# Mixture-of-experts block: all weight chunks of 128-slot blocks in rounded and low parts, four of twelve split by GpSimd

## The chip, the cores and the metric

One core of one Trainium2 chip runs the kernel. The metric is the device time of one execution in microseconds, the median of several runs. The engines are TensorE (PE), VectorE (DVE), ScalarE (ACT), GpSimd (POOL) and SyncE (SP), which issues the loads of weights.

## What is computed

One layer of a streaming encoder for 512 tokens of width 1024 in float32. The first half (window attention, a gated linear recurrence, their merge) is not touched by the change, and is left out here. The second half routes each token to 4 of 32 experts; each expert is a clamped gated unit of two matrix products:

```python
logits = (xf @ w_router + b_router).astype(jnp.float32)
top_val, top_idx = lax.top_k(logits, TOP_K)          # 4 of 32
...
gu = xb @ w_e1[e] + b_e1[e]                          # 1024 -> 2048
gate = jnp.minimum(gu[:, :D_EXPERT], SWIGLU_LIMIT)
up = jnp.clip(gu[:, D_EXPERT:], -SWIGLU_LIMIT, SWIGLU_LIMIT)
act = (up + 1) * (gate * jax.nn.sigmoid(SWIGLU_ALPHA * gate))
return act @ w_e2[e] + b_e2[e]                       # 1024 -> 1024
...
y = jnp.einsum('tkd,tk->td', yrows[dest_by_assign], top_w.astype(yrows.dtype))
```

## The kernel before

**Blocks and turns.** Each expert is one block of rows: 17 of the 32 blocks have 128 slots (kind "A"), 15 have 64 (kind "B"), and tokens that don't fit go to overflow blocks of 128 slots, of which this input has one. The expert stage is a chain of turns. A turn does the up product (w_e1) of its own block and then the down product (w_e2) of the block before. After an opening (the up product of block 0, then the turns `first` and `second`) a loop runs 14 pairs of turns: `odd` has a 128-slot up product and a 64-slot down product, `even` a 64-slot up product and a 128-slot down product. The turns `last`, `overflow` and `finish` close it.

**Chunks.** A block's weights are twelve chunks of 128 x 2048 floats, 1 MB each: chunks 0 to 7 are w_e1, 8 to 11 are w_e2. Each has a buffer `raw[i]` of its own; SyncE loads the next block's chunk into it once TensorE has used the present one (`chunk_used`).

**Rounded and low parts.** A chunk is used as the sum of two parts in the type fp32r. ScalarE rounds it into one of four buffers `hi` (`hi_w`, line 1087), and VectorE subtracts that from the chunk, in place, which gives `lo` (`lo_w`, line 1682; `lo[i]` lies where `raw[i]` lay). `hi_done` counts the roundings, `split_done` the subtractions, and TensorE waits for the latter (`ready`, line 2145). The four buffers `hi` are taken in turn; the next use waits until TensorE has used the chunk four splits back (`slot_free`). The activations are split likewise, by `hi_x`, `lo_x`, `hi_a` and `lo_a`. In a 128-slot block TensorE then does three passes per chunk (rounded x with rounded w, rounded x with low w, low x with rounded w), 12 matmuls of 512 columns; in a 64-slot block two passes, as its stationary operand holds both parts of x in its 128 columns, and its halves are added later by `fold_up` and `fold_y` through the tile `low`.

**Full-precision chunks.** In 128-slot blocks the chunks 3 and 7 (up) and 9 and 11 (down) are not split (`NATIVE_UP`, `NATIVE_DOWN`, line 153): TensorE multiplies the raw chunk with an unsplit copy of the activations (`x32`, `a32`) in float32, in one pass of 4 matmuls, which the profile records as 8. They take no `hi` buffer, no rounding and no subtraction.

**Order of the work.** It is written out by hand for each engine: `turn_a_up` and `turn_b_up` of ScalarE (lines 1131 and 1150) and of VectorE (lines 1723 and 1742), `turn_up` and `turn_down` of TensorE (2173 and 2189), `iteration` of GpSimd (801). GpSimd gathers a block's rows (`gather`, line 774), scatters the finished rows (`scatter`, 788) and frees their buffer (`freed`, 783); ahead of each it does a one-element add, a tick (line 753). VectorE does the GLU steps (`glu_clip` 1709, `glu_out` 1715) between its subtractions. In `turn_b_up` ScalarE copies half of the finished up product to `low` (`up_low`, 1117) for TensorE's fold (line 2163), when up chunk 7 has been used.

Of the kernel before, what the change touches and what calls it, by code (L numbers as in the profile page):

```python
# [13 lines left out]
ALU = mybir.AluOpType  # L14
ACT = mybir.ActivationFunctionType
# [7 lines left out]
P = 128  # L23
# [27 lines left out]
MS = 12  # L51
# [101 lines left out]
NATIVE_UP, NATIVE_DOWN = (3, 7), (9, 11)  # L153


def split_chunks(up, down):

    ups = [] if up is None else [i for i in range(M1) if up == "B" or i not in NATIVE_UP]
    downs = [] if down is None else [i for i in range(M1, MS) if down == "B" or i not in NATIVE_DOWN]
    return ups + downs  # L160


class Turn:


    def __init__(self, b, up, down, splits, slot0, earlier, place=0):
        self.b, self.up, self.down, self.splits, self.slot0 = b, up, down, splits, slot0
        self.chunks = split_chunks(up, down)
        self.place = place
        self.line = earlier[-HS:] + [i - place for i in self.chunks]  # L170

    def split(self, i):

        return self.splits(1, self.chunks.index(i) + 1)
# [11 lines left out]
    def loaded(self, i):  # L186

        return self.b(1, 1 if i < M1 else 0)


def moe_turns():

    def back(up, down):
        return [i - MS for i in split_chunks(up, down)]

    zero = [i - M1 for i in split_chunks("A", None)]
    n0, n1, n2 = len(zero), len(split_chunks("A", "A")), len(split_chunks("B", "A"))
    pair = len(split_chunks("A", "B")) + n2
    at = W_MIX + n0

    def first(b=None):
        return Turn(At(1), "A", "A", At(at), n0 % HS, zero)

    def second(b=None):
        return Turn(At(2), "B", "A", At(at + n1), (n0 + n1) % HS, back("A", "A"))

    start = n0 + n1 + n2
    assert pair % HS == 0 and n1 % HS == 0

    def odd(j):  # L210
        return Turn(At(3, j, 2), "A", "B", Lin(W_MIX + start, j, pair), start % HS, back("B", "A"))

    def even(j):
        return Turn(At(4, j, 2), "B", "A", Lin(W_MIX + start + pair - n2, j, pair), (start + pair - n2) % HS, back("A", "B"))

    end = start + N_PAIRS * pair
    over = end + pair - n2

    def last():
        return Turn(At(LAST), "A", "B", At(W_MIX + end), end % HS, back("B", "A"))  # L220

    def overflow(t):
        earlier = [-4, -3, -2, -1]
        return Turn(At(NE, t), "A", "A", Lin(W_MIX + over, t, n1), over % HS, earlier)

    def finish(n):
        return Turn(At(NE, n), None, "A", Lin(W_MIX + over, n, n1), over % HS, [-4, -3, -2, -1], M1)

    return first, second, odd, even, last, overflow, finish


# [30 lines left out]
def hybrid_block(nc, a, out):  # L262
    with ExitStack() as ctx:
# [157 lines left out]
        split_done = sem("split_done")  # L421
        chunk_used = sem("chunk_used")
# [281 lines left out]
        def _(pool):  # L704
# [105 lines left out]
            b = At(LAST)  # L810
            iteration(b, CAP_A)
# [3 lines left out]
            with pool.Fori(0, N_OVER) as t:  # L815
                with pool.If(n_over > t):
                    b = At(NE, t)
# [8 lines left out]
        def _(act):  # L826
# [241 lines left out]
            zero = [i for i in range(M1) if i not in NATIVE_UP]  # L1068
# [25 lines left out]
            def hi_x(b, kind):  # L1094

                act.wait_ge(xT_ps, b(1, 2))
                if kind == "B":
                    s.activation(x_b[:, :, 0:CAP_B], turned[:, :, 0:CAP_B], ACT.Copy).then_inc(xT_hi, 1)
                else:
                    s.activation(x32[:, :, :], turned_g[:, :, 3, :], ACT.Copy)  # L1100
                    s.activation(x_a[:, :, :, 0:P], turned_g[:, :, 0:3, :], ACT.Copy).then_inc(xT_hi, 1)

            def hi_a(b, kind):

                act.wait_ge(aT_ps, b(1, 0))
                if kind == "B":
                    s.activation(a_b[:, :, 0:CAP_B], turned[:, :, 0:CAP_B], ACT.Copy).then_inc(aT_hi, 1)
                else:
                    s.activation(a32[:, :, :, :], turned_g[:, :, 2:4, :], ACT.Copy)
                    s.activation(a_a[:, :, :, 0:P], turned_g[:, :, 0:2, :], ACT.Copy).then_inc(aT_hi, 1)  # L1110
# [20 lines left out]
            def turn_a_up(u, x_late=False, next_x="B", y=True):  # L1131

                hi_w(u, 0, 1, 2, 4, 5, 6)
                hi_a(u.b, u.down)
                hi_w(u, 8)
                if y:
                    act.wait_ge(chunk_used, u.b(MS, UP0))
                    y_copy(u.b, 2, CAP_A)
                rest = [i for i in u.chunks if i > 8]
                if not x_late:  # L1140
                    hi_w(u, rest[0])
                    hi_x(u.b, next_x)
                    rest = rest[1:]
                hi_w(u, *rest)
                act.wait_ge(chunk_used, u.used(M1 - 1))
                sigmoid(u, CAP_A)
                if x_late:
                    hi_x(u.b, next_x)

            def turn_b_up(u, nb, y_kind="B"):  # L1150
# [14 lines left out]
                hi_w(u, 8)  # L1165
                hi_x(u.b, "A")
                hi_w(u, 10)
# [42 lines left out]
        def _(dve):  # L1210
# [379 lines left out]
            zero = [i for i in range(M1) if i not in NATIVE_UP]  # L1590
# [47 lines left out]
            for q in range(0, TOPK * TT, half):  # L1638
# [23 lines left out]
            v.tensor_tensor(x_a[:, :, :, P:2 * P], ps[:, 6:8, :].rearrange("p g (t n) -> p g t n", n=P)[:, :, 0:3, :],  # L1662
                            x_a[:, :, :, 0:P].bitcast(F32), ALU.subtract).then_inc(xT_done, 1)
# [18 lines left out]
            def lo_w(u, *chunks):  # L1682

                for i in chunks:
                    dve.wait_ge(hi_done, u.split(i))
                    v.tensor_tensor(lo[i][:, :], raw[i][:, :], hi[u.slot(i)][:, :].bitcast(F32), ALU.subtract).then_inc(split_done, 1)  # L1686

            def lo_x(b, kind):

                dve.wait_ge(xT_hi, b(1, 2))  # L1690
                if kind == "B":
                    v.tensor_tensor(x_b[:, :, CAP_B:P], turned[:, :, 0:CAP_B], x_b[:, :, 0:CAP_B].bitcast(F32), ALU.subtract).then_inc(xT_done, 1)
                else:
                    v.tensor_tensor(x_a[:, :, :, P:2 * P], turned_g[:, :, 0:3, :], x_a[:, :, :, 0:P].bitcast(F32), ALU.subtract).then_inc(xT_done, 1)

            def lo_a(b, kind):
# [4 lines left out]
                else:  # L1701
                    v.tensor_tensor(a_a[:, :, :, P:2 * P], turned_g[:, :, 0:2, :], a_a[:, :, :, 0:P].bitcast(F32), ALU.subtract).then_inc(aT_done, 1)  # L1702
# [20 lines left out]
            def turn_a_up(u, x_late=False, next_x="B"):  # L1723
# [6 lines left out]
                rest = [i for i in u.chunks if i > 8]  # L1730
# [41 lines left out]
            lo_w(u, u.chunks[0])  # L1772
            lo_a(u.b, "A")
            lo_w(u, *u.chunks[1:])
# [41 lines left out]
        def _(pe):  # L1816
# [311 lines left out]
            def down_chunk(i, kind, whi):  # L2128

                for kk in range(2):  # L2130
                    k = 2 * (i - M1) + kk
                    if kind == "A" and i in NATIVE_DOWN:
                        passes = [(a32[:, k // 4, k % 2, :], raw[i])]
                    elif kind == "A":
                        a_ = a_a[:, k // 4, k % 2, :]
# [67 lines left out]
            zero = [i for i in range(M1) if i not in NATIVE_UP]  # L2203
            for i in range(M1):
                if i in zero:
                    k = zero.index(i)
                    pe.wait_ge(split_done, W_MIX + k + 1)
                    whi = hi[k % HS]
                else:
                    pe.wait_ge(chunk_in[i], 16 * (mix_uses[i] + 1))  # L2210
# [74 lines left out]
```

## Time and profile before

| what | us |
| --- | --- |
| median of 3 runs | 1825.05 (1824.0 to 1827.08) |
| the profiled execution | 1826.37 |
| its span, first to last instruction | 1824.1 |
| mixer and routing, to the first expert rows (span) | 0 to 630 |
| loop of 14 pairs (span) | about 740 to 1670 |
| mean granted clock of TensorE | 0.954 |

The profile is of one execution. An engine's busy time is the time with an instruction running; the chain of waits goes back from the last instruction to what released each step. Matmul ends are modelled, and the group's busy time leaves out overlaps of its instructions, so the pace of a run of matmuls is read from the chain or from starts.

### The profile page before, as it was taken

How to read it: one execution, taken by the hardware profiler on the slowest of the kernel's cores; microseconds unless marked ns; L12 is line 12 of the kernel's file. 1: busy time of each engine (PE TensorE's matmuls, PEld its weight loads, DVE VectorE, ACT ScalarE, POOL GpSimd, SP SyncE). 2: the span in 40 equal slices, each digit the busy share in tenths (PEclk: the TensorE clock that was granted, in tenths of full speed). 3: DMA queues.
4: the chain of work that ended last, by engine and by line, in shares of the span. 5: the costliest groups of instructions: out<-in, count | busy, mean ns of one | idle time of the engine just before them, and what ended most of it. 6: DMA issues, size and time to landing. Idle time of an engine off the chain costs nothing.

```text
span 1824.1 us, 20657 instructions
## 1 busy us (share of the span) xinstructions
PE 1649.4 (90%) x6773; PEld 1213.6 (67%) x6773; DVE 1387.1 (76%) x1198; ACT 1049.0 (58%) x1038; POOL 313.2 (17%) x301
## 2 busy tenths in 40 slices
PE   2999989988898389999999999999999999999872
PEld 2776667766677367667777776777777766777640
DVE  7878756656547757898889889889889889888626
ACT  2456822556423245677668667767767767766511
POOL 1600000100000102223123132132222312312000
PEclk8999989999998599999999999999999999999985
DMA  8333255312155269999999999999999999999435
GB/s 324 111 139 139 81 179 191 97 47 70 47 215 220 79 245 366 400 408 400 388 402 413 382 391 415 385 384 416 382 373 416 388 375 405 391 378 397 181 146 233
DMA packets 112255, 519.82 MB, mean 285 GB/s; under 512 B 15666, under 2 KB 48978, under 8 KB 57906
## 3 DMA queue, kind: packets, MB, share of 16 engines
q1 hardware_dynamic: 97168, 492.99, 68.8%
q0 software_dynamic: 10208, 17.64, 2.8%
q10 hardware_dynamic: 4834, 8.60, 1.3%
q8 instruction: 26, 0.43, 0.1%
q14 instruction: 19, 0.16, 0.0%
HBM read 514.46 MB, written 19.66 MB: 293 GB/s over the span
## 4 chain that ended last, share of the span: by engine, by line
PE 62%; DVE 18%; issue 10%; ACT 7%; DMA 2%; POOL 2%; ACTq 0%; DVEq 0%; POOLq 0%
PE ps L2125 28%; PE ps L2141 13%; PE ps L1832 9%; DVE lo L1686 7%; PE ps L2042 2%; PE ps L2057 2%; PE ps L2097 2%; ACT hi L1092 2%; POOL gw L622 1%; DVE acc L1235 1%; PE ps L2112 1%; PE ps L1921 1%; ACT hi L860 1%; PE ps L2105 1%; ACT prob L981 1%
## 5 line engine op out<-in xcount | busy, mean ns | idle before, releaser
L1686 DVE TENSOR_TENSOR lo<-raw,hi 128x2048 fp32r<-128x2048 f32 x318 | 716.8, 2285 | 156.5 <-ACT hi L1092 156.5
L1092 ACT ACTIVATE hi<-raw 128x2048 fp32r<-128x2048 f32 x318 | 596.9, 1911 | 231.5 <-PE ps L2125 217.3
L2125 PE MATMUL ps<-hi,x_a 128*128 128x512 f32 x864 | 242.9, 411 | 0.0
L1832 PE MATMUL ps<-hT,hi 128*128 128x512 f32 x704 | 231.4, 404 | 10.4 <-DVE qbd L1445 8.5
L753 POOL TENSOR_TENSOR ticks<-eps 128x1 f32<-128x1 f32 x100 | 75.6, 756 | 738.2 <-ACT ysb L1129 709.2
L2125 PEld LDWEIGHTS ps<-hi,x_a 128*128 128x128 f32 x864 | 162.7, 191 | 42.0 <-issue 9.4
L1832 PEld LDWEIGHTS ps<-hT,hi 128*128 128x128 f32 x704 | 133.5, 190 | 46.5 <-issue 16.2
L2125 PE MATMUL ps<-hi,x_b 128*128 128x512 f32 x480 | 137.1, 407 | 4.0 <-DVE lo L1686 2.8
L1832 PE MATMUL ps<-hT,lo 128*128 128x512 f32 x352 | 138.1, 392 | 0.0
L2141 PE MATMUL ps<-raw,a 128*128 128x512 f32 x288 | 129.4, 592 | 0.0
L2125 PE MATMUL ps<-raw,x 128*128 128x512 f32 x288 | 129.4, 592 | 0.0
L2125 PE MATMUL ps<-lo,x_b 128*128 128x512 f32 x480 | 128.9, 390 | 0.0
L860 ACT ACTIVATE hi<-raw 128x2048 fp32r<-128x2048 f32 (+1 forms) x39 | 69.3, 1781 | 85.5 <-DMA raw<-w_branch_rnn_dram 40.2
L2125 PE MATMUL ps<-lo,x_a 128*128 128x512 f32 x432 | 117.3, 394 | 0.0
L1250 DVE TENSOR_TENSOR lo<-raw,hi 128x2048 fp32r<-128x2048 f32 (+1 forms) x39 | 82.7, 2125 | 42.3 <-ACT hi L860 42.3
L2125 PEld LDWEIGHTS ps<-hi,x_b 128*128 128x128 f32 x480 | 86.8, 188 | 30.1 <-DVE lo L1686 12.6
L2125 PEld LDWEIGHTS ps<-lo,x_b 128*128 128x128 f32 x480 | 90.1, 188 | 19.8
L2141 PE MATMUL ps<-hi,a_a 128*128 128x512 f32 x288 | 93.9, 428 | 7.5 <-DVE a_a L1702 7.5
L765 POOL DMA_INDIRECT xg<-h_d,idx_now x34 | 96.2, 2828 | 17.2 <-issue 17.2
L2125 PEld LDWEIGHTS ps<-lo,x_a 128*128 128x128 f32 x432 | 82.3, 191 | 18.0
L2141 PEld LDWEIGHTS ps<-raw,a 128*128 128x128 f32 x288 | 54.5, 189 | 54.6 <-issue 51.8
L2125 PEld LDWEIGHTS ps<-raw,x 128*128 128x128 f32 x288 | 54.5, 189 | 54.6 <-issue 51.8
(330 smaller groups left out, 2460.4 us busy)
## 6 DMA issues: line engine op xcount, KB each, us to landing
raw<-w_e_dram SPq DMA_DIRECT2D x396, 1024.0 KB, 8.7
raw<-w_ada_dram SPq DMA_DIRECT2D x24, 1024.0 KB, 6.8
raw<-w_in_dram SPq DMA_DIRECT2D x15, 1024.0 KB, 5.4
raw<-w_merge_gate_dram SPq DMA_DIRECT2D x8, 1024.0 KB, 5.2
yk<-yk_d SPq DMA_DIRECT2D x4, 2048.0 KB, 14.5
raw<-w_branch_rnn_dram SPq DMA_DIRECT2D x8, 640.0 KB, 6.3
raw<-w_branch_attn_dram SPq DMA_DIRECT2D x4, 1024.0 KB, 4.8
raw<-w_out_dram SPq DMA_DIRECT2D x4, 1024.0 KB, 4.8
```

The costliest lines, as they stand in the source:

```text
L753: return g.tensor_tensor(ticks[:, n:n + 1], eps[:, :], eps[:, :], ALU.add)
L765: pool.indirect_dma_start(out=xg[:, :], out_offset=None, in_=h2_d[:, :], in_offset=bass.IndirectOffsetOnAxis(ap=idx.bitcast(U32), axis=0), ...
L860: s.activation(hi[hi_slot(w)][:, 0:c], raw[n % RS][:, 0:c], ACT.Copy).then_inc(hi_done, 1)
L1092: s.activation(hi[u.slot(i)][:, :], raw[i][:, :], ACT.Copy).then_inc(hi_done, 1)
L1250: v.tensor_tensor(lo[n % RS][:, 0:c], r[:, 0:c], hi[hi_slot(ww)][:, 0:c].bitcast(F32), ALU.subtract).then_inc(split_done, 1)
L1686: v.tensor_tensor(lo[i][:, :], raw[i][:, :], hi[u.slot(i)][:, :].bitcast(F32), ALU.subtract).then_inc(split_done, 1)
L1832: last = mm(ps[:, bank, :], wk[:, k, c0:c0 + P], acts[xa][:, k0 + k, :], start=start and k == 0 and q == 0, stop=stop and k == kn - 1 and ...
L2042: last = mm(ps[:, t % 4, :].rearrange("p (c q) -> p c q", q=CHUNK), wk[:, k, (t % 2) * P:(t % 2) * P + P], attn[:, k, :, xa, :], start=k = ...
L2057: last = mm(ps[:, 2 * i + h, :], mrgT[xa][:, 2 * q + kk, i * P:(i + 1) * P], wk[:, kk, h * 512:(h + 1) * 512], start=q == 0 and kk == 0 an ...
L2097: last = nc.tensor.transpose(ps[:, 6 + k // 4, k % 4 * P:(k % 4 + 1) * P], xg[:, k * P:(k + 1) * P], ident[:, :])
L2125: last = mm(ps[:, q, :], x_, w[:, q * 512:(q + 1) * 512], start=False, stop=i == M1 - 1, skip_group_check=True)
L2141: last = mm(ps[:, 4 + h, :], a_, w[:, kk * DE + h * 512:kk * DE + (h + 1) * 512], start=i == M1 and kk == 0 and n == 0, stop=i == MS - 1 a ...
```

## The change

All chunks of 128-slot blocks are split in two parts; the full-precision pass, `x32` and `a32` go. `x_a` and `a_a` hold all eight slices, each split by one copy of ScalarE and one subtraction of VectorE. In the 128-slot blocks of the turns the subtractions of chunks 3, 7, 9 and 11 are GpSimd's, counted by a semaphore of their own (`pool_split`); block 0's up product is split by VectorE alone. ScalarE rounds these four chunks too. In GpSimd's queue the subtractions of 3 and 7 stand ahead of an odd turn's gather, which now comes before the scatter; those of 9 and 11 stand around the `freed` of an even turn. The diff, cut to its core:

```diff
-NATIVE_UP, NATIVE_DOWN = (3, 7), (9, 11)
+POOL_UP, POOL_DOWN = (3, 7), (9, 11)
 def split_chunks(up, down):
-    ups = [] if up is None else [i for i in range(M1) if up == "B" or i not in NATIVE_UP]
-    downs = [] if down is None else [i for i in range(M1, MS) if down == "B" or i not in NATIVE_DOWN]
-    return ups + downs
+    return ([] if up is None else list(range(M1))) + ([] if down is None else list(range(M1, MS)))
+def pool_chunks(up, down):
+    return (list(POOL_UP) if up == "A" else []) + (list(POOL_DOWN) if down == "A" else [])
...
-        x_a = z("x_a", [P, 2, 3, 2 * P], F32R, 68)
-        x32 = z("x32", [P, 2, P], F32, 74)
+        x_a = z("x_a", [P, KT, 2 * P], F32R, 68)
...
-        a_a = z("a_a", [P, 2, 2, 2 * P], F32R, 92)
+        a_a = z("a_a", [P, KT, 2 * P], F32R, 100)
-        a32 = z("a32", [P, 2, 2, P], F32, 104)
-        ysb = z("ysb", [P, D], F32, 100)
+        ysb = z("ysb", [P, D], F32, 92)
...
+            def lo_w(u, i):
+                pool.wait_ge(hi_done, u.rounded(i))
+                g.tensor_tensor(lo[i][:, :], raw[i][:, :], hi[u.slot(i)][:, :].bitcast(F32), ALU.subtract).then_inc(pool_split, 1)
+            def turn_a_up(u, cap):
+                lo_w(u, 3)
+                lo_w(u, 7)
+                gather(u.b, 2, u.b(2, 0))
+                scatter(u.b, 2, cap, u.b(2, 1))
+                freed(u.b, 2)
+            def turn_b_up(u, cap):
+                scatter(u.b, 2, cap, u.b(2, 0))
+                gather(u.b, 2, u.b(2, 1))
+                lo_w(u, 9)
+                freed(u.b, 2)
+                lo_w(u, 11)
+            u = first()
+            for i in (3, 7, 9, 11):
+                lo_w(u, i)
             gather(At(1), 2, 3)
-            def iteration(b, cap):
-                scatter(b, 2, cap, b(2, 0))
-                gather(b, 2, b(2, 1))
-                freed(b, 2)
-            iteration(At(2), CAP_A)
+            turn_b_up(second(), CAP_A)
             with pool.Fori(0, N_PAIRS) as j:
-                iteration(At(3, j, 2), CAP_A)
-                iteration(At(4, j, 2), CAP_B)
+                turn_a_up(odd(j), CAP_A)
+                turn_b_up(even(j), CAP_B)
...
                 with pool.If(n_over > t):
...
+                    for i in (3, 7, 9, 11):
+                        lo_w(u, i)
...
+            u = finish(n_over)
+            for i in u.pool:
+                lo_w(u, i)
...
             def turn_a_up(u, x_late=False, next_x="B", y=True):
-                hi_w(u, 0, 1, 2, 4, 5, 6)
+                hi_w(u, 0, 1, 2, 3, 4, 5, 6)
                 hi_a(u.b, u.down)
-                hi_w(u, 8)
+                hi_w(u, 7, 8)
...
-                hi_w(u, 8)
+                hi_w(u, 8, 9)
                 hi_x(u.b, "A")
-                hi_w(u, 10)
+                hi_w(u, 10, 11)
                 act.wait_ge(chunk_used, u.used(M1 - 1))
                 up_low()
...
-                if kind == "A" and i in NATIVE_UP:
-                    passes = [(x32[:, i // 4, :], raw[i])]
-                elif kind == "A":
-                    x_ = x_a[:, i // 4, i % 4, :]
+                if kind == "A":
+                    x_ = x_a[:, i, :]
                     passes = [(x_[:, 0:P], whi), (x_[:, 0:P], lo[i]), (x_[:, P:2 * P], whi)]
...
-                if i in u.chunks:
-                    pe.wait_ge(split_done, u.split(i))
-                    return hi[u.slot(i)]
-                pe.wait_ge(chunk_in[i], u.b(16, 16 * (mix_uses[i] + (1 if i < M1 else 0))))
+                pe.wait_ge(pool_split if i in u.pool else split_done, u.split(i))
+                return hi[u.slot(i)]
```

## Rows read from the trace of the kernel before

**Rows 1.** Page, part 1: busy us, share of the span and instructions of each engine.

```profile
PE 1649.4 (90%) x6773; PEld 1213.6 (67%) x6773; DVE 1387.1 (76%) x1198; ACT 1049.0 (58%) x1038; POOL 313.2 (17%) x301
```

**Rows 2.** Stretches: us, busy us and instructions by engine, granted clock, DMA share, GB/s.

```profile
1033.10:1099.40 66.30, 65.34 (x271) 47.35 (x271) 57.17 (x35) 47.15 (x33) 18.26 (x14) 1.00 0.98 391
1099.40:1137.30 37.90, 36.94 (x155) 26.80 (x154) 35.81 (x23) 32.78 (x23) 10.26 (x7) 1.00 1.01 422
```

**Rows 3.** Waits of ScalarE, 800 to 1700 us: waiter, releaser: us in total, times, longest.

```profile
ACT hi L1092 <- PE ps L2125: 181.9, 110, 5.0
...
ACT hi L1092 <- PE ps L2141: 10.4, 13, 0.8
```

**Rows 4.** Chain that ended last, one pair: start us, us, what.

```profile
966.84 1.93 ACT hi L1092
...
985.21 1.09 PE ps L2097 x8
...
1006.13 5.48 PE ps L2125 x24
...
1012.55 8.94 PE ps L2125 x32
```

**Rows 5.** Groups by line and shape, 800 to 1700 us: busy us, mean ns, idle before.

```profile
L1686 DVE TENSOR_TENSOR lo<-raw,hi 128x2048 fp32r<-128x2048 f32 x270 | 608.7, 2285 | 114.2 <-ACT hi L1092 114.2
L1092 ACT ACTIVATE hi<-raw 128x2048 fp32r<-128x2048 f32 x269 | 505.1, 1911 | 192.7 <-PE ps L2125 181.9 <-PE ps L2141 10.4
...
L1713 DVE TENSOR_SCALAR gmin<-ps 128x1024 f32<-128x1024 f32 x14 | 17.0, 1214 | 0.0
...
L1694 DVE TENSOR_TENSOR x_a<-ps,x_a 128x768 fp32r<-128x768 f32 x14 | 13.3, 947 | 0.0
...
L1702 DVE TENSOR_TENSOR a_a<-ps,a_a 128x512 fp32r<-128x512 f32 x13 | 8.8, 681 | 0.0
```

**Rows 6.** Timeline, ScalarE and TensorE, where a 64-slot turn's up phase ends.

```profile
1124.42 1.93 ACT L1120 ACTIVATE low<-ps 64x1024 fp32r<-64x1024 f32 x2 [1.72 <-PE ps L2125]
...
1127.19 1.07 PE L2163 MATMUL ps<-low,down 128*128 128x512 f32 x4
```

**Rows 7.** Groups of GpSimd alone, whole span: busy us, mean ns, idle before.

```profile
L735 POOL MEMSET acc<- 128x2048 f32 x1 | 1.8, 1812 | 139.4 <-PE ps L1921 139.4
...
L719 POOL TENSOR_SCALAR_AFFINE_SELECT before<-ones 128x128 f32<-128x128 f32 x1 | 0.3, 303 | 0.0
...
L707 POOL MEMSET ones<- 128x128 f32 x1 | 0.2, 205 | 0.0
...
L708 POOL MEMSET eps<- 128x1 f32 x1 | 0.1, 98 | 0.0
```

**Rows 8.** Timeline, GpSimd and VectorE: start us, us, engine, line, operation, idle before.

```profile
322.30 3.52 POOL L742 MEMSET qbd<- 64x4096 f32 x1 [104.57 <-PE ps L1935]
...
322.82 2.28 DVE L1250 TENSOR_TENSOR lo<-raw,hi 128x2048 fp32r<-128x2048 f32 x1
...
633.78 1.06 POOL L765 DMA_INDIRECT xg<-h_d,idx_now  x1 [0.53 <-issue]
...
1089.20 0.19 POOL L753 TENSOR_TENSOR ticks<-eps 128x1 f32<-128x1 f32 x1
1089.89 3.12 POOL L765 DMA_INDIRECT xg<-h_d,idx_now  x1 [0.51 <-issue]
...
1117.60 4.48 DVE L1686 TENSOR_TENSOR lo<-raw,hi 128x2048 fp32r<-128x2048 f32 x2
...
1117.77 2.17 POOL L753 TENSOR_TENSOR ticks<-eps 128x1 f32<-128x1 f32 x1 [21.89 <-ACT ysb L1129]
...
1119.80 4.48 DVE L1686 TENSOR_TENSOR lo<-raw,hi 128x2048 fp32r<-128x2048 f32 x2
...
1124.21 0.95 DVE L1694 TENSOR_TENSOR x_a<-ps,x_a 128x768 fp32r<-128x768 f32 x1
...
1124.41 0.19 POOL L753 TENSOR_TENSOR ticks<-eps 128x1 f32<-128x1 f32 x1
```

More of the change, by code:

```diff
@@ L150, in __call__, with __init__, rounded @@
         return n if self.var is None else self.var * (m * self.stride) + n
[L153 removed]
+POOL_UP, POOL_DOWN = (3, 7), (9, 11)
 def split_chunks(up, down):
[L158 to L160 removed]
+    return ([] if up is None else list(range(M1))) + ([] if down is None else list(range(M1, MS)))
+def pool_chunks(up, down):
+    return (list(POOL_UP) if up == "A" else []) + (list(POOL_DOWN) if down == "A" else [])
 class Turn:
[L166 to L167 removed]
+    def __init__(self, b, up, down, rounds, lows, pool_lows, slot0, earlier, place=0):
+        self.b, self.up, self.down, self.rounds, self.lows, self.pool_lows, self.slot0 = b, up, down, rounds, lows, pool_lows, slot0
         self.chunks = split_chunks(up, down)
+        self.pool = pool_chunks(up, down)
+        self.vector = [i for i in self.chunks if i not in self.pool]
         self.place = place
         self.line = earlier[-HS:] + [i - place for i in self.chunks]
+    def rounded(self, i):
+        return self.rounds(1, self.chunks.index(i) + 1)
     def split(self, i):
[L174 removed]
+        return self.pool_lows(1, self.pool.index(i) + 1) if i in self.pool else self.lows(1, self.vector.index(i) + 1)
     def slot(self, i):
@@ L194, in back, with counts, plus @@
         return [i - MS for i in split_chunks(up, down)]
[L196 to L199, printed above, removed]
+    def counts(up, down):
+        n, p = len(split_chunks(up, down)), len(pool_chunks(up, down))
+        return n, n - p, p
+    def plus(*rows):
+        return tuple(sum(r) for r in zip(*rows))
+    zero = [i - M1 for i in range(M1)]
@@ L201, in first, with fixed, along @@
+    c1, c2 = counts("A", "A"), counts("B", "A")
+    pair = plus(counts("A", "B"), c2)
+    at1 = (W_MIX + M1, W_MIX + M1, 0)
+    at2 = plus(at1, c1)
+    start = plus(at2, c2)
+    assert c1[0] % HS == 0 and c2[0] % HS == 0 and pair[0] % HS == 0 and M1 % HS == 0
+    def fixed(row):
+        return [At(n) for n in row]
+    def along(row, var, step):
+        return [Lin(n, var, st) for n, st in zip(row, step)]
     def first(b=None):
-        return Turn(At(1), "A", "A", At(at), n0 % HS, zero)
+        return Turn(At(1), "A", "A", *fixed(at1), 0, zero)
@@ L204, in second @@
     def second(b=None):
-        return Turn(At(2), "B", "A", At(at + n1), (n0 + n1) % HS, back("A", "A"))
-    start = n0 + n1 + n2
-    assert pair % HS == 0 and n1 % HS == 0
+        return Turn(At(2), "B", "A", *fixed(at2), 0, back("A", "A"))
     def odd(j):
-        return Turn(At(3, j, 2), "A", "B", Lin(W_MIX + start, j, pair), start % HS, back("B", "A"))
+        return Turn(At(3, j, 2), "A", "B", *along(start, j, pair), 0, back("B", "A"))
     def even(j):
-        return Turn(At(4, j, 2), "B", "A", Lin(W_MIX + start + pair - n2, j, pair), (start + pair - n2) % HS, back("A", "B"))
@@ L216, in moe_turns @@
-    end = start + N_PAIRS * pair
-    over = end + pair - n2
+        return Turn(At(4, j, 2), "B", "A", *along(plus(start, counts("A", "B")), j, pair), 0, back("A", "B"))
+    end = tuple(s + N_PAIRS * p for s, p in zip(start, pair))
+    over = plus(end, counts("A", "B"))
     def last():
-        return Turn(At(LAST), "A", "B", At(W_MIX + end), end % HS, back("B", "A"))
+        return Turn(At(LAST), "A", "B", *fixed(end), 0, back("B", "A"))
     def overflow(t):
-        earlier = [-4, -3, -2, -1]
-        return Turn(At(NE, t), "A", "A", Lin(W_MIX + over, t, n1), over % HS, earlier)
+        return Turn(At(NE, t), "A", "A", *along(over, t, c1), 0, [-4, -3, -2, -1])
@@ L421, in hybrid_block @@
         split_done = sem("split_done")
+        pool_split = sem("pool_split")
         chunk_used = sem("chunk_used")
@@ L798, in _ @@
             gather(At(0), 2, 2)
-            gather(At(1), 2, 3)
-            def iteration(b, cap):
-                scatter(b, 2, cap, b(2, 0))
-                gather(b, 2, b(2, 1))
-                freed(b, 2)
-            iteration(At(2), CAP_A)
-            with pool.Fori(0, N_PAIRS) as j:
-                iteration(At(3, j, 2), CAP_A)
-                iteration(At(4, j, 2), CAP_B)
-            b = At(LAST)
-            iteration(b, CAP_A)
+            first, second, odd, even, last, overflow, finish = moe_turns()
+            def lo_w(u, i):
[16 more added lines that the diff above has]
+                lo_w(u, i)
+            gather(At(1), 2, 3)
+            turn_b_up(second(), CAP_A)
+            with pool.Fori(0, N_PAIRS) as j:
+                turn_a_up(odd(j), CAP_A)
+                turn_b_up(even(j), CAP_B)
+            u = last()
+            b = u.b
+            turn_a_up(u, CAP_A)
             scatter(b, 1, CAP_B, b(2, 2))
@@ L1066, in _ @@
             h2_columns(TT - 1)
-            zero = [i for i in range(M1) if i not in NATIVE_UP]
+            zero = list(range(M1))
             def hi_first(k0, k1):
@@ L1588, in _ @@
             ins.then_inc(wsub, 1)
-            zero = [i for i in range(M1) if i not in NATIVE_UP]
+            zero = list(range(M1))
             def lo_first(k0, k1):
@@ L1684, in lo_w @@
                 for i in chunks:
-                    dve.wait_ge(hi_done, u.split(i))
+                    dve.wait_ge(hi_done, u.rounded(i))
                     v.tensor_tensor(lo[i][:, :], raw[i][:, :], hi[u.slot(i)][:, :].bitcast(F32), ALU.subtract).then_inc(split_done, 1)
@@ L1729, in turn_a_up @@
                 lo_w(u, 8)
-                rest = [i for i in u.chunks if i > 8]
+                rest = [i for i in u.vector if i > 8]
                 if not x_late:
@@ L1771, in _ @@
             glu_out(u.b, "A")
-            lo_w(u, u.chunks[0])
+            lo_w(u, u.vector[0])
             lo_a(u.b, "A")
-            lo_w(u, *u.chunks[1:])
+            lo_w(u, *u.vector[1:])
             tl = Steps(dve, tail_step)
@@ L2202, in _ @@
             pe.wait_ge(xT_done, 1)
-            zero = [i for i in range(M1) if i not in NATIVE_UP]
+            zero = list(range(M1))
             for i in range(M1):
[L2205 to L2210, printed above, removed]
+                pe.wait_ge(split_done, W_MIX + i + 1)
+                whi = hi[i % HS]
                 if i == 0:
```

27 lines of the change are left out of this document (11 added, 16 removed).

## The prediction

> **What bounds the kernel now.** I read the page's engine shares first, then the stretches, the chain, the groups of one loop stage, and last GpSimd's own instructions against VectorE's. TensorE is busy 1649 of 1824 us and VectorE 1387 [rows 1]. The expert stage is a loop of 14 pairs (one 128-slot turn, one 64-slot turn); one pair lasts 66.3 us, and in it TensorE is busy 65.3 us, VectorE 57.2 and ScalarE 47.2, at full granted clock [rows 2]. The reader is to see that TensorE has 1 us to spare in a pair and VectorE 9. The DMA engines are busy 0.98 of it at 391 GB/s, yet ScalarE's rounding waits for TensorE's release of a slot alone, never for a load [rows 3], and a stretch of the pair moved 422 GB/s [rows 2]. So loads are near a limit but are not what ends last. The chain of one pair runs through TensorE in the 128-slot half and the down half, and through ScalarE's rounding, VectorE's low parts and the GLU steps for 18 us where the 64-slot turn begins (966.84 to 985.21) [rows 4]: there TensorE gets through a chunk faster than VectorE, whose subtraction takes 2.3 us [rows 5]. TensorE bounds the pair, VectorE stands just behind it.
>
> **The change, part by part.**
>
> *TensorE.* Two up and two down chunks of each 128-slot block are now one full-precision pass of 8 recorded matmuls each. In the chain 32 matmuls (two split chunks and one such chunk) take 8.94 us and two split chunks, 24 matmuls, 5.48, so the full-precision chunk costs 3.46 and a split one 2.74 [rows 4]: 0.72 us less each, 2.9 us per pair, 65.3 to 62.4 busy.
>
> *ScalarE.* Four more roundings of 1.91 us per pair, 7.6 us; its copies of x and of the activations, two each, become one each of the same columns, which I leave at nothing [rows 5]. From 47.2 to 55 of a pair: covered by TensorE while that is the bound. One place is not covered: in the 64-slot turn chunk 11's rounding now stands ahead of the copies that the fold needs (two, 1.93 us together) [rows 6]. Chunk 11's slot of hi comes free only when up chunk 7 has been used, which is also what those copies wait for; so they come 1.9 us later. Before, the copies began at 1124.42 and ended 1126.35, and the fold started at 1127.19 [rows 6]: 0.8 us of cover, plus some waking, so about 1.3 us of TensorE's time is lost if TensorE is still the bound.
>
> *Slots of hi.* The four slots covered up to six chunks when two of a block's chunks used none; now exactly four chunks, 11 us of TensorE in a 128-slot up phase. A rounding and a GpSimd subtraction fit in that. I cost it at nothing, its cover being those 11 us.
>
> *VectorE's own work.* The count of its subtractions stays 20 in a pair. Its low parts of x and of the activations become 1024 wide instead of 768 and 512: 0.95 and 0.68 us become about 1.22 each, the price of the 1024-wide reads of PSUM [rows 5]. That adds 0.8: 57.2 to 58.0.
>
> *GpSimd's new work.* Four subtractions of 128x2048, two inputs in SBUF, per pair. No row shows one. The low end is its memset of that size, 1.81 us, which only writes [rows 7]. Reading costs more: a select of 128x128 with one input takes 0.30 and a memset of that size 0.20 us [rows 7]; taking off the 0.10 us of a one-element memset [rows 7], each stream of data adds about as much as the write. Three streams one after the other would be 0.1 + 3 x 1.71 = 5.2; two, with the write beside the reads, 3.5. I take the middle, 4.4 rounded up to 4.5 for the semaphore and issue around it, and keep 3.5 to 5.2 as the usual bounds and 1.8 as the extreme. The Trainium skill (GPSIMD Engine Reference, section 3.1 Elementwise) gives 4497 ns for an add of 2048 fp32 columns; by that the sum would come out the same.
>
> *Whether GpSimd's work lies beside VectorE's.* This decides the case. A one-element add on GpSimd takes 0.19 us when VectorE does no subtraction (1089.20). At 1117.77 it took 2.17, ending at 1119.94, while VectorE's subtraction ran from 1117.60 to about 1119.88; a gather's issue that takes 1.06 us at 633.78 took 3.12 at 1089.89, beside one [rows 8]. A GpSimd memset that only writes is not stretched by a subtraction in its middle, nor the subtraction by it (322.30 and 322.82) [rows 8]. So an instruction of GpSimd that reads SBUF and a VectorE subtraction with two SBUF inputs exclude each other. The tick also got in at the first boundary, though VectorE's next subtraction followed at once, at 1119.80 [rows 8]. I take it that a GpSimd subtraction gets in likewise at the next boundary and holds VectorE off for its 4.5 us. The trace doesn't show that direction, as nothing on GpSimd that reads is long. The Trainium skill (SBUF — State Buffer, section Who interferes with whom) says that whichever starts first holds the shared read port for its whole instruction, and it names just this combination. By that rule VectorE waits out each GpSimd subtraction; without it the pair could be as short as the lower ends below.
>
> *The sum for a pair.* VectorE 58.0 plus 4 x 4.5 = 76.0. What reads PSUM on VectorE has one input in SBUF at most, and a tick ran its 0.19 us inside such an instruction (1124.41 in 1124.21) [rows 8]; so it can run beside a GpSimd subtraction: four GLU reads of 1.2 us and four low parts of 0.7 to 1.2, some 8.4 us in all. Were all of them to fall there, the pair would be 67.6; were none, 76. Walking the order of a pair with these durations, only the low parts of x and the activations and a piece of one GLU read meet such a subtraction, about 2 us: 74.0 us. TensorE's 62.4 fits inside with 11 us of idle; its lead over VectorE is used up within the first pair. So each pair grows by 7.7 us, 14 pairs by 108.
>
> Outside the loop 14 more GpSimd subtractions come: four in the first turn, two in the second, two in the last, four in the one overflow block, two in the final down phase. By the loop's net 1.9 each they'd add 27, but the blocks with 128 slots in both halves have two VectorE subtractions fewer than a loop turn, and more TensorE time to hide them under; the first block's up phase gains two cheaper chunks, their low parts made by VectorE. Between 0 and 27 I take 11. GpSimd's gathers and scatters now stand between its subtractions; a gathered block is transposed only in the next turn, about 30 us on, so I cost their delay at nothing.
>
> 1826.4 (the profiled execution; its span is 1824.1) + 108 + 11 = 1945; that execution is 1.3 us above the median of the runs, so **1944**.
>
> **Rivals.**
>
> *GpSimd's subtraction doesn't hold VectorE off* (faster). For it: the trace shows exclusion one way only. Against: what GpSimd is kept from while VectorE has it, VectorE should be kept from in its turn. Then TensorE stays the bound: 66.3 − 2.9 + 1.3 for the late fold = 64.7, 14 x −1.6 = −22, and about −3 outside: 1801; without the late fold 1783. It decides where VectorE's subtractions keep their 2.3 us while GpSimd's run. The loads wouldn't stop it: 66.3 x 391/422 = 61.4 us. A subtraction as cheap as the memset, 1.8 us, ends there too: 58.0 + 7.2 − 2 = 63.2 is below TensorE's 64.7. Together 0.14.
>
> *VectorE always goes first and GpSimd fills its gaps* (a little slower). Then what the two exclude each other from governs, the 67.6 above: 14 x 1.3 + 5 = +23, 1850. Against it: the tick that got in ahead of a queued subtraction. 0.05.
>
> *The two sides balance*: a subtraction of some 2.6 us, where VectorE's 58.0 + 10.4 − 2 meets 66.3: no change. 0.03.
>
> *Exclusion with another price*: at 3.5 us a pair is 70.0 and the whole about 1884, at 5.2 it is 76.8 and about 1986. That is the forecast's own spread; with the forecast 0.78.
>
> **Numbers.** The likeliest case gives 1944, its spread 1884 to 1986. For the bounds of the overlap (67.6 to 76, and longer where TensorE's lateness holds back slots) I widen to 1860 to 2010; left out are the faster case, the balance and part of the gap-filling case, below 2 in 10. About 0.2% is what a measurement of this kernel tells from no change. Slower 0.78 + 0.05 = 0.83, same 0.03, faster 0.14.
>
> **What would show it.** Right: 70 GpSimd subtractions (4 x 14 and 14), each near 4.5 us or more by their own waiting; VectorE's subtractions with a mean well above 2.29 us, or gaps of that size ahead of them; a pair near 74 us; TensorE idle some 11 us per pair, waiting for low parts; VectorE and GpSimd hardly overlapping on subtractions; DMA rate down to 355 GB/s. Wrong: VectorE's mean still 2.29 with GpSimd's subtractions beside it, and a pair below 66 us; or a bound elsewhere, such as ScalarE's roundings ahead of the folds, or TensorE's granted clock falling from 1.00 with its new idle time.

## The result, and the profile after

The changed kernel takes 1968.99 us (median of 4 runs) beside 1825.17 before: 1.0795 times as long, interval 1.0782 to 1.0809. That is 144 us slower, where 119 were forecast; the range held it.

The page's engine shares of the changed kernel, which answer to [rows 1]:

```profile
PE 1642.6 (84%) x7061; PEld 1277.5 (65%) x7061; DVE 1628.6 (83%) x1200; ACT 1182.8 (60%) x1073; POOL 742.5 (38%) x371
```

VectorE has 241 us more busy time with two instructions more, and GpSimd 429 us more with 70 more. One pair of the loop, from one VectorE step (the read of `gmin`) to the same step a pair later; columns as in [rows 2]:

```profile
1154.10:1229.12 75.02, 65.24 (x288) 50.97 (x287) 71.04 (x35) 54.53 (x36) 42.17 (x18) 0.98 0.89 349
```

The pair lasts 75.0 us instead of 66.3. VectorE runs the same 35 instructions and is busy 71.0 us instead of 57.2; TensorE has 9.8 us of idle instead of 1, at a granted clock of 0.98 instead of 1.00; the loads have gone from 0.98 to 0.89 of the DMA engines. The 14 pairs make 14 x 8.7 = 122 of the 144 us; the turns outside the loop the other 22.

TensorE's waits from 850 to 1650 us (total us, times, longest), once in each of eleven pairs, add up to 9.7 of these 9.8 us:

```profile
PE ps L2176 <- DVE lo L1725: 43.6, 11, 4.0
PE ps L2196 <- ACT low L1159: 20.5, 11, 1.9
PE ps L2151 <- DVE lo L1725: 17.1, 11, 1.6
PE ps L2136 <- DVE a_a L1741: 13.2, 11, 1.2
PE ps L2162 <- DVE lo L1725: 10.7, 11, 1.0
```

The first, in the down product of an even turn, is for chunk 10's low part, which VectorE makes; none of the five is for GpSimd. The second is the fold's wait for ScalarE's copies; the other three stand where the even turn's up product begins.

VectorE's dearest groups in the changed kernel's loop, 850 to 1650 us, then GpSimd's subtraction by tile over the whole run (shortest, median and longest duration in ns):

```profile
L1725 DVE TENSOR_TENSOR lo<-raw,hi 128x2048 fp32r<-128x2048 f32 x214 | 523.5, 2486 | 39.3 <-ACT hi L1133 38.2
L1746 DVE COPY sel<-owner 96x128 bf16 x11 | 105.4, 9584 | 0.0
```

```profile
L820 POOL TENSOR_TENSOR lo<-raw,hi x70: 4519/4606/6802, 667.7 to 1908.7; 128x2048 fp32r<-128x2048 f32 x70
```

A subtraction of VectorE has gone from 2285 to 2486 ns in the mean [rows 5], and a copy of 96x128 in bf16, which makes the selector `sel`, takes 9.58 us in every even turn. GpSimd's subtraction takes 4.5 us where nothing holds it and up to 6.8 where something does. The two engines side by side, in the timelines of the changed kernel (start, length, and in brackets the idle time before):

```profile
1178.49 9.58 DVE L1746 COPY sel<-owner 96x128 bf16 x1
1187.99 2.28 DVE L1725 TENSOR_TENSOR lo<-raw,hi 128x2048 fp32r<-128x2048 f32 x1
```

```profile
1177.64 1.05 POOL L781 DMA_INDIRECT xg<-h_d,idx_now  x1
1178.72 4.57 POOL L820 TENSOR_TENSOR lo<-raw,hi 128x2048 fp32r<-128x2048 f32 x1
1183.24 0.20 POOL L769 TENSOR_TENSOR ticks<-eps 128x1 f32<-128x1 f32 x1
1183.39 4.59 POOL L820 TENSOR_TENSOR lo<-raw,hi 128x2048 fp32r<-128x2048 f32 x1
...
1199.72 6.29 POOL L820 TENSOR_TENSOR lo<-raw,hi 128x2048 fp32r<-128x2048 f32 x1 [11.74 <-ACT hi L1133]
...
1212.51 4.60 POOL L820 TENSOR_TENSOR lo<-raw,hi 128x2048 fp32r<-128x2048 f32 x1 [6.50 <-ACT hi L1133]
```

```profile
1199.25 2.28 DVE L1725 TENSOR_TENSOR lo<-raw,hi 128x2048 fp32r<-128x2048 f32 x1
1203.30 4.86 DVE L1725 TENSOR_TENSOR lo<-raw,hi 128x2048 fp32r<-128x2048 f32 x1 [1.78 <-ACT hi L1133]
...
1215.18 6.29 DVE L1725 TENSOR_TENSOR lo<-raw,hi 128x2048 fp32r<-128x2048 f32 x2 [2.02 <-ACT hi L1133]
```

The copy stands over both of GpSimd's subtractions, of chunks 9 and 11, and ends 0.1 us after the second (1187.98). Its record starts 0.2 us ahead of the first, while GpSimd still issues its gather (until 1178.69). In the kernel before, this copy takes 0.21 us; it has one input, so the hold is not confined to the two-input instructions that the prediction named. At 1199.72 it is GpSimd that waits, until VectorE's subtraction ends at 1201.53, and then it runs to 1206.01; VectorE's next one, begun at 1203.30, is held until then and ends 2.15 us later. The last two subtractions of GpSimd shown, of chunks 3 and 7, lie in part where VectorE waits for a rounding (1.78 and 2.02 us). What was seen one way only in [rows 8] holds both ways.

### The profile page after: what moved, and what is told of

It reads as the page before. It is cut to its first block, busy times and chain, and to the rows that moved or that the text cites. A ratio compares the mean times of both kernels' runs of the same rounds, so it can differ in the third digit from the quotient of the medians.

```text
span 1966.8 us, 21462 instructions
## 1 busy us (share of the span) xinstructions
PE 1642.6 (84%) x7061; PEld 1277.5 (65%) x7061; DVE 1628.6 (83%) x1200; ACT 1182.8 (60%) x1073; POOL 742.5 (38%) x371
## 4 chain that ended last, share of the span: by engine, by line
PE 41%; DVE 27%; issue 18%; ACT 8%; DMA 3%; POOL 2%; DVEq 0%; ACTq 0%; POOLq 0%; SPq 0%
PE ps L2162 17%; DVE lo L1725 14%; PE ps L1871 8%; PE ps L2176 6%; ACT hi L1133 4%; PE ps L2081 2%; PE ps L2096 2%; PE ps L2151 2%; POOL lo L820 1%; ACT hi L901 1%; DVE acc L1274 1%; DVE a_a L1741 1%; PE ps L1960 1%; PE ps L2136 1%; DVE x_a L1733 1%
## 5 line engine op out<-in xcount | busy, mean ns | idle before, releaser
L1133 ACT ACTIVATE hi<-raw 128x2048 fp32r<-128x2048 f32 x388 | 733.6, 1913 | 312.6 <-PE ps L2162 197.5
L1725 DVE TENSOR_TENSOR lo<-raw,hi 128x2048 fp32r<-128x2048 f32 x318 | 792.9, 2533 | 90.0 <-ACT hi L1133 88.7
L820 POOL TENSOR_TENSOR lo<-raw,hi 128x2048 fp32r<-128x2048 f32 x70 | 354.0, 5058 | 316.1 <-ACT hi L1133 306.9
L2162 PE MATMUL ps<-hi,x_a 128*128 128x512 f32 x1152 | 303.6, 399 | 2.6 <-DVE lo L1725 2.6
L2162 PEld LDWEIGHTS ps<-hi,x_a 128*128 128x128 f32 x1152 | 216.5, 190 | 48.7 <-DVE lo L1725 3.0
L2176 PE MATMUL ps<-hi,a_a 128*128 128x512 f32 x576 | 187.2, 437 | 69.6 <-DVE lo L1725 59.5
L769 POOL TENSOR_TENSOR ticks<-eps 128x1 f32<-128x1 f32 x100 | 132.0, 1320 | 230.9 <-DMA yk_d<-ysb,idx_now 132.0
L2176 PEld LDWEIGHTS ps<-hi,a_a 128*128 128x128 f32 x576 | 118.7, 213 | 111.5 <-DVE lo L1725 71.1
L1746 DVE COPY sel<-owner 96x128 bf16 (+3 forms) x33 | 156.4, 4739 | 0.0
L2176 PE MATMUL ps<-lo,a_a 128*128 128x512 f32 x288 | 100.0, 432 | 0.0
```

The source lines that it names most:

```text
L769: return g.tensor_tensor(ticks[:, n:n + 1], eps[:, :], eps[:, :], ALU.add)
L820: g.tensor_tensor(lo[i][:, :], raw[i][:, :], hi[u.slot(i)][:, :].bitcast(F32), ALU.subtract).then_inc(pool_split, 1)
L1133: s.activation(hi[u.slot(i)][:, :], raw[i][:, :], ACT.Copy).then_inc(hi_done, 1)
L1746: v.tensor_copy(sel["AB".index(kind)][:, 0:cap], owner[:, bass.DynSlice(b(1, 1), 1)].to_broadcast([3 * NE, cap])).then_inc(sel_done, 1)
L2162: last = mm(ps[:, q, :], x_, w[:, q * 512:(q + 1) * 512], start=False, stop=i == M1 - 1, skip_group_check=True)
L2176: last = mm(ps[:, 4 + h, :], a_, w[:, kk * DE + h * 512:kk * DE + (h + 1) * 512], start=i == M1 and kk == 0 and n == 0, stop=i == MS - 1 a ...
```

## The experiments

The theory: GpSimd's subtraction and VectorE's two-input instructions (and its copy of `sel`) exclude each other, and that is the loss. Rival A: the loss is in the rest of the change, four more roundings, a lookahead of exactly four chunks, the late fold. Rival B: GpSimd's result is merely late, so that TensorE waits for it.

**p_memset.** GpSimd writes zeros instead of subtracting, behind a one-element add that waits for the rounding.

```diff
...
-g.tensor_tensor(lo[i][:, :], raw[i][:, :], hi[u.slot(i)][:, :].bitcast(F32), ALU.subtract).then_inc(pool_split, 1)
+tick(4 + (3, 7, 9, 11).index(i))
+g.memset(lo[i][:, :].bitcast(F32), 0.0).then_inc(pool_split, 1)
```

> The changed kernel, but GpSimd fills the low part of its four chunks with zeros (a one-element add that waits, then a memset of 128x2048) in place of the subtraction; the low parts of those chunks are left out. Theory (GpSimd's subtraction excludes VectorE's two-input instructions and costs VectorE about 14 us a pair): VectorE's subtraction falls back from a mean of 2.53 to 2.29 us, the copy of sel from 9.6 to 0.2 us, and the pair from 75.0 to 64 to 66 us, TensorE's work plus the late fold; whole 1795 to 1830 us. Rival A (four more roundings, four-chunk lookahead of the hi buffers, the late fold): the pair stays at 73 to 75 us, whole 1940 to 1970. Rival B (GpSimd's result is merely late and TensorE waits for it): also near 1800, so this run does not tell it from the theory.

Measured 1867.5 us, ratio 1.0229 (1.0212 to 1.0246). Its pair, and its groups of VectorE and GpSimd in the loop:

```profile
1114.33:1183.07 68.74, 63.04 (x288) 50.05 (x287) 57.69 (x35) 54.52 (x36) 29.70 (x24) 1.00 0.97 383
```

```profile
L1726 DVE TENSOR_TENSOR lo<-raw,hi 128x2048 fp32r<-128x2048 f32 x232 | 523.9, 2286 | 100.1 <-ACT hi L1134 100.1
```

```profile
L821 POOL MEMSET lo<- 128x2048 f32 x47 | 84.8, 1805 | 0.0
```

102 us of the 144 go with the subtraction, VectorE is back at 57.7 us and 2286 ns, so a memset that only writes does not stretch its subtraction. (The copy of `sel`, expected at 0.2 us, has a record of 1.52 us in the mean; VectorE's next subtraction starts under it and takes its usual 2.28.) The wait for chunk 10 is gone, as the list of p_memset's waits under p_memset_fold shows. But 42 us stay, where theory and forecast had a time near that of before: TensorE's work has fallen to 63.0, near the 62.4 worked out, and still the pair is 68.7. Both the theory and Rival A are right, for a part each.

**v_all.** All subtractions on VectorE (`POOL_UP, POOL_DOWN = (), ()`, the four chunks in VectorE's lists, none in GpSimd's).

> The changed kernel with all subtractions on VectorE, none on GpSimd. Theory: VectorE's pair is 58.0 + 4 x 2.2 = 66.8 us of work and becomes the bound: pair 67 to 69 us, whole 1840 to 1870 us, so faster than with GpSimd's help. Rival A: roundings, lookahead and late fold are all still there, so the pair stays at 73 us or more, whole 1940 or more. Rival B: VectorE gets no slower from GpSimd, so its 9 us more of work bring it to the 67 us as well, but the 14 us by which its instructions are stretched would stay.

Measured 1864.9 us, 1.0219 (1.0202 to 1.0236), a pair of 68.8 us:

```profile
1043.10:1111.86 68.76, 63.05 (x288) 50.04 (x287) 66.14 (x39) 54.54 (x36) 20.20 (x14) 1.00 0.96 381
```

This is 104 us faster than with GpSimd's help, against Rival A's 1940 and against the stretching that Rival B leaves. VectorE's 8.4 us of added work cost nothing next to p_memset, and TensorE's four waits are the same as there to 0.1 us, so VectorE's sum does not bound either kernel.

**b_idle.** The kernel before, with GpSimd subtractions that nobody waits for.

```diff
...
+            def idle_work(b, k0, k1):
+                for k in range(k0, k1):
+                    pool.wait_ge(idle_done, b(4, k - 7))
+                    g.tensor_tensor(spare[:, :], gate_m[:, :], gate_f[:, :], ALU.subtract).then_inc(idle_done, 1)
...
                 gather(b, 2, b(2, 1))
+                idle_work(b, 0, 2)
                 freed(b, 2)
+                idle_work(b, 2, 4)
```

> The kernel before, with GpSimd work added that nobody waits for: in each turn from the second on, four subtractions of 128x1024 of two constant tiles into a spare tile, so the columns of two chunks per turn and four per pair. Nothing else is changed. Theory (exclusion): VectorE is held off for some 4 x 4.6 = 18 us per pair less what falls into its 9 us of idle time and beside its reads of PSUM: the pair goes from 66.3 to 70 to 75 us, whole 1880 to 1950, and VectorE's subtractions show a mean of 2.45 us or more. Rivals A and B: nobody waits for GpSimd here, so the pair stays at 66.3 and the whole at 1825 to 1830.

Measured 1921.1 us, 1.0522 (1.0504 to 1.0539), a pair of 73.2 us. VectorE's and GpSimd's subtractions in its loop:

```profile
L1697 DVE TENSOR_TENSOR lo<-raw,hi 128x2048 fp32r<-128x2048 f32 x220 | 611.7, 2823 | 31.7 <-ACT hi L1103 31.1 <-issue 0.6
```

```profile
L806 POOL TENSOR_TENSOR spare<-gate_m,gate_f 128x1024 f32<-128x1024 f32 x87 | 390.8, 4492 | 3.9
```

This is the exclusion alone: VectorE's subtraction goes to 2823 ns, and 96 us are lost to work on which nothing depends. Rival B has no place for that; in this loop no other engine waits for GpSimd, so a late gather or scatter is not the loss either.

**sel_act.** The copy of `sel` on ScalarE instead of VectorE.

```diff
-                select(u.b, "A")
...
+                s.activation(sel["AB".index(kind)][:, 0:cap], owner[:, bass.DynSlice(b(1, 1), 1)].to_broadcast([3 * NE, cap]), ACT.Copy).then_inc(sel_done, 1)
...
```

> The changed kernel with the copy of sel moved from VectorE to ScalarE. In the changed kernel that copy stands 9.6 us in an even turn, over both of GpSimd's subtractions of chunks 9 and 11. Theory in two forms. If a waiting VectorE subtraction gets in between two GpSimd subtractions, chunk 10's low part comes about 4 us earlier and the pair loses 2 to 3 us: whole 1925 to 1940. If VectorE waits until GpSimd's queue pauses, whatever its instruction is, chunk 10's subtraction shows 11 to 12 us in place of the copy, and the whole stays at 1965 to 1972. Rivals A and B: no change, 1965 to 1972, and no stretched subtraction.

Measured 1964.8 us, 1.0764 (1.0743 to 1.0786). VectorE's timeline where the copy stood:

```profile
1177.19 11.36 DVE L1733 TENSOR_TENSOR lo<-raw,hi 128x2048 fp32r<-128x2048 f32 x1 [0.22 <-ACT hi L1133]
```

The second form of the theory holds: chunk 10's subtraction now takes 11.36 us, 2.28 of its own and the rest over GpSimd's two. The copy was only the one that stood in line.

**b_short.** What is left is Rival A's part. The kernel before, with a lookahead shorter by one split.

```diff
-        return self.b(MS, UP0 + self.line[self.chunks.index(i)] + 1)
+        return self.b(MS, UP0 + self.line[self.chunks.index(i) + 1] + 1)
```

> The kernel before with one thing changed: ScalarE's rounding into a hi buffer waits until TensorE has used the chunk three splits back instead of four, so the lookahead is one chunk shorter. Theory (the lookahead is worth time): the pair goes from 66.3 to 68 to 71 us, whole 1850 to 1895. Rival, as the prediction held (the slots cost nothing, their cover being 11 us of TensorE): 1823 to 1830.

Measured 1903.5 us, 1.0432 (1.0415 to 1.0450), a pair of 71.5 us, longer than expected even. TensorE's waits in its loop:

```profile
PE ps L2112 <- DVE lo L1686: 25.9, 11, 2.4
PE ps L2141 <- DVE lo L1686: 15.6, 22, 0.7
PE ps L2125 <- DVE lo L1686: 9.7, 10, 1.0
PE ps L2097 <- DVE a_a L1702: 8.2, 12, 0.8
```

TensorE waits at the first chunk of an even turn (the bias matmuls of line 2112 stand behind the wait for it) and in the down phase. One chunk of lookahead less costs the kernel before 5.2 us a pair.

**p_memset_fold.** In p_memset, chunk 11's rounding behind the copies for the fold.

```diff
-                hi_w(u, 10, 11)
+                hi_w(u, 10)
                 act.wait_ge(chunk_used, u.used(M1 - 1))
                 up_low()
+                hi_w(u, 11)
```

> The kernel with GpSimd's zeros in place of its subtractions (low parts of those chunks left out), and in the even turn ScalarE's rounding of chunk 11 moved behind the two copies that TensorE's fold waits for. Without that move TensorE waited 24.3 us in 13 folds. Theory: the late fold is one of the two remaining losses (the other is the shorter lookahead of the hi buffers), so the pair goes from 68.7 to 66.8 to 67.2 us and the whole from 1867 to 1838 to 1848 us. Rival: VectorE's order of work sets the even turn anyway, and the wait only moves on: whole 1860 to 1868.

Measured 1853.7 us, 1.0154 (1.0135 to 1.0174); pair 68.2. TensorE's waits in the loop of p_memset, the same 800 us of the run:

```profile
PE ps L2197 <- ACT low L1160: 22.5, 12, 1.9
PE ps L2152 <- DVE lo L1726: 17.0, 11, 1.6
PE ps L2137 <- DVE a_a L1742: 14.3, 12, 1.2
PE ps L2163 <- DVE lo L1726: 10.8, 11, 1.0
```

The wait of 1.9 us a pair at the fold is real, but the pair gets only 0.5 us shorter: with the copies first, TensorE waits for chunk 11's low part (12.7 us in 12 waits in 850 to 1650). Some 4 us of the rest of the 14 are the clock: in the profiled executions four pairs of p_memset and one of p_memset_fold ran at a granted clock of 0.98 instead of 1.00 and took 70.4 and 70.9 us. The time lies between the two expectations.

**up_split and one_split.** From the kernel before, no GpSimd: up chunks 3 and 7, or 3 alone, split by VectorE (`NATIVE_UP` is `()` or `(7,)`; the slots of hi start anew in each turn, each waiting for the last chunk that used it).

> From the kernel before: only the up chunks 3 and 7 of 128-slot blocks are split, by VectorE; the down chunks 9 and 11 stay in full precision, GpSimd splits nothing. TensorE's work per pair falls by 1.4 us to 63.9, VectorE's rises by 2 x 2.2 + 0.3 to 61.9, and the fold is not late. Theory (lookahead): in the odd turn the rounding of chunk 11 now waits for up chunk 7 instead of 6, and that takes back what TensorE gains: pair 65.8 to 68 us, whole 1818 to 1850. Rival (slots cost nothing): pair 64.8 to 65.2, whole 1803 to 1812.

> From the kernel before: only up chunk 3 of 128-slot blocks is split, by VectorE; 7, 9 and 11 stay in full precision. TensorE's work per pair falls by 0.7 us to 64.6, VectorE's rises by 2.5 to 59.7. Theory (lookahead): chunk 7 still takes no hi buffer, so chunk 11's rounding comes as early as before, and part of the 0.7 us stays: pair 65.6 to 66.4, whole 1814 to 1827. Rival (slots cost nothing): the same 0.7 us in full, 1814 to 1816. A time above 1830 would say that the lookahead ahead of chunk 7 counts as well.

Measured 1838.0 us, 1.0065 (1.0048 to 1.0082), pair 67.5, and 1841.4 us, 1.0087 (1.0070 to 1.0104), pair 67.4. Part of the chain of up_split, one pair:

```profile
1100.28 1.93 ACT hi L1095
...
1105.58 1.21 DVE gmin L1715
1106.79 2.21 DVE lo L1688
...
1120.11 2.10 DVE lo L1688
...
1122.31 0.69 DVE a_a L1704
...
1123.12 1.09 PE ps L2099 x8
...
1167.78 1.93 ACT hi L1095
```

From the rounding behind the last up chunk of an odd turn (1100.28) 23 us run through ScalarE and VectorE to TensorE's transposes (1123.12), and only then does TensorE set the pace, up to the same rounding a pair later. In the kernel before, the same stretch takes 18 us [rows 4]. TensorE waits 1.6 and 1.0 us in it for VectorE's low parts, at the same two places and as long as in p_memset. Even without GpSimd, a chunk cheaper for TensorE does not pay here. For one_split the expectation missed: it lost as much with half the saving. With its slots starting anew in each turn, the first three roundings of an even turn each wait for a later chunk than if the slots ran on, just where this chain runs (in up_split only the first two of an odd turn do, which the chain does not pass); how much of its loss that is wasn't tried.

**b_early, up_early and v_early.** The activations' low part ahead of chunk 5's subtraction in the even turn; v_early is v_all with that and with the fold's copies first.

```diff
-                lo_w(u, 2, 3, 4, 5)
+                lo_w(u, 2, 3, 4)
                 lo_a(u.b, u.down)
-                lo_w(u, 6, 7, 8)
+                lo_w(u, 5, 6, 7, 8)
```

> The kernel before with one move on VectorE: in the even turn the low part of the activations is made ahead of chunk 5's subtraction, not behind it. TensorE's wait for it ahead of its transposes was 8.8 us in 13 turns, 0.7 each. Theory (what binds is the chain of VectorE instructions between the end of an odd turn's up phase and that low part): the transposes come about 2.2 us earlier on VectorE's side, TensorE loses its 0.7 us wait, 14 x 0.7 = 10: whole 1811 to 1820. Rival (TensorE's own work binds): chunk 5's subtraction then comes 0.7 us late and takes it back, 1822 to 1828.

> The kernel with only the up chunks 3 and 7 split by VectorE, and the same move. Theory: its chain between the odd turn's up chunk 7 and the even turn's transposes sets the pair of 67.5 us, and it gets shorter by up to 2.2 us less what chunk 5's subtraction then lacks: 66.0 to 66.8, whole 1814 to 1828. Rival (TensorE's own work binds): no change, 1836 to 1840.

> The changed kernel with all subtractions on VectorE, ScalarE's rounding of chunk 11 behind the copies for the fold, and the same move. Theory: the fold's wait (1.9 us a pair) and part of the wait for the transposes (1.2 us) go, and VectorE's 66.8 us of work become the bound: pair 67.0 to 67.8, whole 1838 to 1850. Rival (the four hi buffers set the pace whatever the order): 1860 to 1867.

Measured 1825.2 us, 1.0004 (0.9995 to 1.0013); 1838.9 us, 1.0081 (1.0067 to 1.0095); 1849.2 us, 1.0131 (1.0115 to 1.0146), pair 68.1. The move is worth nothing in the first two, so both theories missed and the rival's times came. The wait for the transposes (0.7 us a pair) is gone from both traces, and the pairs stay at 66.3 and 67.5; where the gain goes wasn't isolated. v_early came out at the upper end of its whole, its pair just above the 67.8 expected; next to v_all it gains 16 us, about as much as the fold's move gave p_memset. No version tried beats the kernel before.

## Why the prediction was right

**The exclusion and its price: right.** GpSimd's subtraction takes 4.52 us at its shortest, 4.61 in the median; 4.5 was taken from rows that bounded it at 3.5 and 5.2. The two engines hold each other (6.29, 4.86 and 9.58 us above), also in the direction that the trace of before didn't show. The Trainium skill (SBUF — State Buffer, section Who interferes with whom) says that a VectorE instruction with two SBUF inputs contends with a GpSimd instruction that reads SBUF, and not with one that only writes it. The trace agrees: VectorE's subtraction took 4.86 us behind GpSimd's and 2.286 in the mean beside memsets. Without the reading subtraction 102 of the 144 us are gone.

**VectorE as the bound of the pair: so in its even half alone.** The pair was to last as long as VectorE's work and its hold, with no idle. VectorE is idle for 75.0 − 71.0 = 4.0 us, and the chain, which in the even half runs mostly through VectorE, passes to TensorE for the odd half:

```profile
1187.99 2.29 DVE lo L1725
...
1190.32 7.36 PE ps L2176 x24
...
1222.61 1.93 ACT hi L1133
```

What holds up TensorE is the copy over chunks 9 and 11, behind which chunk 10's low part comes 4.0 us late. The hold by chunks 3 and 7 is not on this chain, and 3.8 us of these two subtractions lie in VectorE's idle time. That is most of why VectorE's hold is 71.0 − 58.0 = 13.0 us and not 18 − 2 = 16; VectorE's own work was put at 58.0, and p_memset shows 57.7. Behind TensorE's wait its granted clock falls, which the prediction had named as a sign of being wrong:

```profile
1190.30:1206.00 15.70, 15.68 (x66) 12.48 (x67) 13.89 (x8) 7.67 (x4) 6.28 (x1) 0.89 0.60 216
```

At 0.89 a part of this stretch ran at the lower of the clock's two levels, 1.2 GHz, and the rest at 2.4. The 24 matmuls that follow the wait take 7.36 us here, and 5.75 in a pair of sel_act at a granted clock of 1.00 (starting at 1188.60 there). That pair of sel_act lasts 74.9 us all the same, so the clock alone does not set the pair.

**The pair: 74.0 forecast, 75.0 measured, which is partly luck.** The prediction's own pair without the hold was 64.7, so it put the hold at 9.3 us. Without the hold the pair lasts 68.7 (p_memset), so the hold is worth 6.3: 4.0 of waiting and 2.2 by which TensorE's work is longer (65.2 instead of 63.0). The pair without the hold was 4.0 too short and the hold 3.0 too dear. ScalarE (54.5, forecast 55) and the loads (349 GB/s, forecast 355) came as worked out. TensorE's work at full clock came to 63.0 (forecast 62.4), a saving of 2.3 us and not 2.9.

**The step that failed: "Slots of hi … I cost it at nothing".** A full-precision chunk took no hi buffer, and so let the roundings run a chunk further ahead. With every chunk split, each rounding waits for the chunk four back. The cover of 11 us that was named holds inside a 128-slot up phase: in p_memset no wait of TensorE lies there. It fails where the even turn begins, as ScalarE and VectorE must there have chunks ready for a TensorE that takes them faster than VectorE makes them. In p_memset TensorE waits there 1.6 us at the first chunk and 1.0 at a later one, where it waited nothing and 0.2 in the kernel before: 2.4 us a pair that were put at nothing. up_split has the same two waits, with no GpSimd and no late fold. b_short, where the lookahead is shorter by one split throughout, loses 5.2 us a pair.

Two more waits add to it. The one for the transposes went from 0.7 to 1.2, as VectorE's low part of the activations takes 1.2 us instead of 0.7. The fold's, put at 1.3, is 1.9. Together they turn the 2.3 us that TensorE saves into a pair 2.4 us longer than before (68.7).

**The faster rival fell with it.** It was to give 1801 us if GpSimd didn't hold VectorE. p_memset comes nearest to that case, at 1867.5: the change is slower by 42 us even without the exclusion. The chance of 0.14 stood on the unpriced slots, not only on the exclusion.

**Outside the loop** 22 us, 11 forecast: the same net 1.9 per GpSimd subtraction that was worked out for the loop would have given 27.

Left open: how much of the 42 us each of these waits would give back if it went. Moving the fold's copies gave 0.5 us a pair for a wait of 1.9. For the lookahead a fifth hi buffer would tell; it wasn't tried.

## What to carry to other kernels

Work handed to GpSimd is not free for VectorE: a subtraction of two SBUF tiles on GpSimd takes 4.5 us and VectorE's own two-input instructions, here also a copy, stand still for it, twice the 2.3 us that VectorE would have needed. Ask first what the two engines exclude each other from, and look for it in small instructions that are stretched (a 0.19 us add that takes 2.17). And where a cheaper path takes a shared buffer that the dearer one didn't, price the lookahead that is lost, by a run with one buffer's use delayed, before counting the gain.

## What the runs showed of the hardware that was not expected

Which engine goes next, when both have work that excludes the other's, followed no one rule here. In the changed kernel GpSimd's subtractions got in after one VectorE instruction at most: the longest of its 70 subtractions, 6.80 us, is 2.28 above the shortest, one subtraction of VectorE. VectorE did not get in between the two GpSimd subtractions of an even turn, which followed each other at once with a tick between: it waited 9.58 us as a copy and 11.36 us as a subtraction, over both.

In b_idle it went the other way in every pair:

```profile
1181.38 14.24 POOL L806 TENSOR_TENSOR spare<-gate_m,gate_f 128x1024 f32<-128x1024 f32 x1
1182.31 11.08 DVE L1697 TENSOR_TENSOR lo<-raw,hi 128x2048 fp32r<-128x2048 f32 x5
```

Here one GpSimd subtraction, which waits for the result of the one before, took 14.24 us, while five VectorE subtractions in a row kept their usual length. The mean of 4.49 us shown for b_idle hides this: most of these subtractions take 2.4 or 4.3 us, and one in each pair 14.2. What decides between the two outcomes stays open.
